# One retention layer with its MLP on eight cores: a new order of reads and spreads in the opening, and of row sums, U's end, z and the MLP's first units behind the keys

**Profile.** The page is one execution under the profiler, slowest core; times in us unless marked ns, Lnnn a source line. Parts: engine busy times, 40 slices in busy tenths (PEclk is TensorE's granted clock), DMA queues, the critical chain, the costliest instruction groups (busy, mean ns, idle before and its releaser), DMA issues.

```text
span 387.1 us, 5039 instructions; the slowest of 8 cores (383.5 to 387.1 us)
## 1 busy us (share of the span) xinstructions
PE 364.7 (94%) x1870; PEld 294.5 (76%) x1870; DVE 295.9 (76%) x384; ACT 213.6 (55%) x306; POOL 37.3 (10%) x37
## 2 busy tenths in 40 slices
PE   3898999999999999999999999989999999999992
PEld 2676767787788887899788877767876888888882
DVE  2256664794669999856999459989969999798874
ACT  4465242440002466856612249977559996987942
POOL 0102000056313540000000000011000000000000
PEclk9999999999999999999999999999999999999997
DMA  8999975134897799999899947999999999999901
GB/s 185 339 328 328 332 239 164 54 128 143 276 321 193 235 297 313 338 340 328 265 293 341 350 160 199 312 317 298 340 330 345 305 317 328 348 328 317 336 35 55
DMA packets 29053, 104.54 MB, mean 270 GB/s; under 512 B 3490, under 2 KB 3618, under 8 KB 28900
## 3 DMA queue, kind: packets, MB, share of 16 engines
q1 hardware_dynamic: 28516, 102.83, 82.5%
q0 software_dynamic: 368, 1.31, 1.1%
q10 hardware_dynamic: 144, 0.07, 0.1%
HBM read 103.67 MB, written 0.52 MB: 269 GB/s over the span
## 4 chain that ended last, share of the span: by engine, by line
PE 53%; issue 26%; DVE 11%; ACT 2%; POOL 1%; POOLq 0%; DVEq 0%; ACTq 0%
PE bank L1147 15%; PE bank L1148 15%; PE bank L1149 15%; DVE wsplit L754 5%; PE bank L1374 4%; DVE bank L1012 1%; PE bank L1198 1%; DVE ut L754 1%; PE bank L1215 1%; DVE z L1031 1%; PE bank L1171 1%; DVE zt L754 1%; POOL o_sq L454 1%; PE bank L1384 1%; PE bank L1206 1%
## 5 line engine op out<-in xcount | busy, mean ns | idle before, releaser
L503 ACT ACTIVATE wsplit<-stage 128x1024 fp32r<-128x1024 f32 x55 | 56.2, 1060 | 68.3 <-DMA stage<-weights_in 36.8
L754 DVE TENSOR_TENSOR wsplit<-stage,wsplit 128x1024 fp32r<-128x1024 f32 x55 | 69.3, 1303 | 12.3 <-ACT wsplit L503 11.9
L1147 PE MATMUL bank<-xt,wsplit 128*128 128x512 f32 x128 | 52.1, 407 | 1.5 <-DVE xt L825 1.5
L1148 PE MATMUL bank<-xt,wsplit 128*128 128x512 f32 x128 | 50.0, 391 | 0.0
L1149 PE MATMUL bank<-xt,wsplit 128*128 128x512 f32 x128 | 49.9, 390 | 0.0
L754 DVE TENSOR_TENSOR wsplit<-mlp_stage,wsplit 128x1024 fp32r<-128x1024 f32 x31 | 35.9, 1220 | 1.1 <-ACT wsplit L503 1.1
L503 ACT ACTIVATE wsplit<-mlp_stage 128x1024 fp32r<-128x1024 f32 x31 | 31.3, 1060 | 2.2 <-PE bank L1149 2.1
L1147 PEld LDWEIGHTS bank<-xt,wsplit 128*128 128x128 f32 x128 | 24.0, 188 | 9.9 <-DVE xt L825 3.1
L754 DVE TENSOR_TENSOR wsplit<-rows_stage,wsplit 128x1024 fp32r<-128x1024 f32 x23 | 27.3, 1219 | 1.4 <-ACT wsplit L503 1.2
L1149 PEld LDWEIGHTS bank<-xt,wsplit 128*128 128x128 f32 x128 | 24.0, 188 | 5.3
L1148 PEld LDWEIGHTS bank<-xt,wsplit 128*128 128x128 f32 x128 | 24.1, 188 | 4.3
(11 more groups left out here) (190 smaller groups left out, 747.3 us busy)
## 6 DMA issues: line engine op xcount, KB each, us to landing
stage<-weights_in SPq DMA_DIRECT2D x55, 512.0 KB, 9.5
mlp_stage<-weights_in SPq DMA_DIRECT2D x31, 512.0 KB, 17.7
stage<-mod_in SPq DMA_DIRECT2D x29, 512.0 KB, 9.3
rows_stage<-weights_in SPq DMA_DIRECT2D x23, 512.0 KB, 15.8
stage<-xtok_in SPq DMA_DIRECT2D x8, 512.0 KB, 10.7
zt_stage<-weights_in SPq DMA_DIRECT2D x8, 512.0 KB, 10.7
keys_stage<-mod_in SPq DMA_DIRECT2D x6, 512.0 KB, 19.4
x_stage<-weights_in SPq DMA_DIRECT2D x6, 512.0 KB, 11.6
```

The source lines that it names most:

```text
L503: act.activation(split_part(s, 0), staged_unit(p), ACT.Copy).then_inc(hi_made, 1)
L754: return v.tensor_tensor(into, value, high.bitcast(F32), ALU.subtract)
L1147: mm(into, stationary(0), moving(0), start=start, stop=False)
L1148: mm(into, stationary(0), moving(1), start=False, stop=False)
```

**Starting point.**

| | before |
|---|---|
| time, median of 3 runs | 388.37 us (388.36 to 388.55) |
| the profiled execution's own time | 389.0 us |
| its span, the slowest of 8 cores | 387.1 us (the cores: 383.5 to 387.1) |
| busy share PE, PEld, DVE, ACT, POOL | 94%, 76%, 76%, 55%, 10% |
| PE busy | 364.7 us in 1870 matmuls |
| chain of waits: PE, issue, DVE, ACT, POOL | 53%, 26%, 11%, 2%, 1% |
| DMA moved | 104.54 MB, mean 270 GB/s |

**Computes.**

```python
cond = jax.nn.silu(c)
mod = cond @ ada_w[l] + ada_b[l]
sh1, sc1, gt1, sh2, sc2, gt2 = [m[:, None, :] for m in jnp.split(mod, 6, axis=-1)]
h = rms_norm(x, norm_mix_g[l]) * (1.0 + sc1) + sh1
y = retention(h, ret_w_in[j], ret_w_out[j])
x = x + (1.0 + gt1) * y
h = rms_norm(x, norm_mlp_g[l]) * (1.0 + sc2) + sh2
x = x + (1.0 + gt2) * squared_relu_mlp(h, mlp_w1[l], mlp_w2[l])
return rms_norm(x, final_norm_g)

def retention(h, w_in, w_out):        # 4 heads, keys 256 wide, values 512 wide
    q, k, v, g = jnp.split(h @ w_in, [RET_QK, 2 * RET_QK, 2 * RET_QK + RET_V], axis=-1)
    ...                               # rotate q and k, scores with decay, o = scores @ v
    o = rms_norm(o).reshape(b, s, RET_V).astype(h.dtype)
    return (jax.nn.silu(g) * o) @ w_out
```

**Modification.** In the opening both ScalarE and VectorE read the turned x, square it and make diagonals in another order, and TensorE turns tile 7 in two parts with keys between. The sums over tokens are made in two parts, with two products of token tile 0 between them. The last two token tiles run panel by panel together. The shifted sums are made by ScalarE ahead, into a buffer of three, and gain and shift of U are one operation of VectorE. The mean of the heads' squares and its inverse root are made for two heads at once, with units of weights split between. One more unit of the MLP is split ahead of the rest of h2. (One line of semaphore names is left out of the diff.)

```diff
@@ -204,8 +204,12 @@
                 zt_stage = sb("zt_stage", [P, 4, UNIT], into=first)
             zt = sb("zt", [P, 2, VT, P], F32R, into=b_late)
             with ExitStack() as first:
-                qt = sb("qt", [P, 2 * HEADS, P], into=first)
-                table = sb("table", [P, HEADS, P], into=first)
+                with ExitStack() as early:
+                    qt = sb("qt", [P, 2 * HEADS, P], into=early)
+                    table = sb("table", [P, HEADS, P], into=early)
+                with ExitStack() as late:
+                    shifted_sums = sb("shifted_sums", [P, 3, HALF], into=late)
+                sb("shifted_sums_pad", [P, 3, HALF], into=first)
                 gate = sb("gate", [P, HEADS, DV], into=first)
             hid_t = sb("hid_t", [P, 2, 2 * KT, P], F32R, into=b_late)
             with ExitStack() as first:
...
@@ -476,9 +480,9 @@
             pool.wait_ge(unit_used, through(("x", TT - 1)))
             pool.dma_start(x_own[:, :], xtok[0]).then_inc(late_in, 16)
-            for h in range(HEADS):
-                pool.wait_ge(o_mean, h + 1)
-                inverse_root(o_sq[:, 2, h:h + 1], o_sq[:, 1, h:h + 1]).then_inc(o_scale, 1)
+            for pair in range(2):
+                pool.wait_ge(o_mean, pair + 1)
+                inverse_root(o_sq[:, 2, 2 * pair:2 * pair + 2], o_sq[:, 1, 2 * pair:2 * pair + 2]).then_inc(o_scale, 1)
             pool.dma_start(gfin_row[:, :], gfin).then_inc(gfin_in, 16)
             pool.wait_ge(x1_sum, 1)
             inverse_root(x_sq[:, 0, 3:4], x_sq[:, 0, 2:3]).then_inc(x1_scale, 1)
@@ -561,10 +565,10 @@
             h_high(0, 0)
             read_mod1(1)
             square(4)
+            read_x(4)
             h_high(1, 0)
+            read_x(5)
             square(5)
-            read_x(4)
-            read_x(5)
             square(7)
             read_x(6)
             read_x(7)
@@ -637,33 +641,36 @@
                         last = act.activation(sc[:, 0, tile, chunk(h)], s, ACT.Copy, scale=col[:, h, tile:tile + 1])
                 last.then_inc(sc_hi, 1)
+            def shift_sums(j):
+                if j >= 3:
+                    act.wait_ge(u_made, j - 2)
+                act.activation(shifted_sums[:, j % 3, :], rowsum[:, :], ACT.Copy, scale=shifts[:, 0, j:j + 1]).then_inc(sums_shifted, 1)
             for n in range(8):
                 score_high(n)
             act.wait_ge(rowsum_done, 1)
             act.activation(rowsum[:, :], bank[ROWSUM_BANK][:, :], ACT.Copy).then_inc(rowsum_read, 1)
-            for i in range(2, TT):
+            split_hi(("x", 2))
+            act.wait_ge(rowsum_read, 1)
+            act.wait_ge(sc_masked, HEADS)
+            for j in range(3):
+                shift_sums(j)
+            for i in range(3, TT):
                 split_hi(("x", i))
-            weights_hi(W_V, 5)
-
-            def u_gain(j):
-                if j < KT - 1:
-                    act.wait_ge(u_done, j + 1)
-                else:
-                    act.wait_ge(unit_used, through(("x", TT - 1)))
-                b = bank[U_BANKS[j]][:, :]
-                act.activation(b, b, ACT.Copy, scale=gains[:, 0, j:j + 1]).then_inc(u_gained, 1)
+            weights_hi(W_V, 4)
             def u_high(j):
-                act.wait_ge(u_shifted, j + 1)
+                act.wait_ge(u_made, j + 1)
                 act.activation(ut[:, 0, j, :], bank[U_BANKS[j]][:, :], ACT.Copy).then_inc(u_hi, 1)
-            u_gain(0)
-            for j in range(1, KT):
-                u_gain(j)
-                u_high(j - 1)
-                if j >= 4:
-                    weights_hi(W_V + 5 + j - 4, 1)
+            for j in range(KT - 1):
+                u_high(j)
+                if j + 3 < KT:
+                    shift_sums(j + 3)
+            weights_hi(W_V + 4, 1)
             u_high(KT - 1)
+            weights_hi(W_V + 5, 4)
             def o_square(h):
                 act.wait_ge(unit_used, through(("w", W_V + V_ORDER.index((h // 2, KT - 1)))))
@@ -692,7 +699,7 @@
             for n in range(2):
                 act.wait_ge(x1_made, n + 1)
                 act.activation(x1n[:, half(n)], x1[:, half(n)], ACT.Square, accum_out=x_sq[:, 0, n:n + 1]).then_inc(x1_squared, 1)
-            weights_hi(W_MLP + 2, 1)
+            weights_hi(W_MLP + 2, 2)
             act.wait_ge(mods2_done, 3)
             def h2_high(j):
                 act.wait_ge(h2_made[j // 4], j % 4 + 1)
@@ -729,7 +736,7 @@
             for i, (kind, b) in enumerate(MLP_ORDER):
                 for kt in range(KT):
-                    if (i, kt) >= (0, 3):
+                    if (i, kt) >= (0, 4):
                         split_hi(mlp_unit(i, kt))
                     if (i, kt) == (0, 5):
                         gate_row(1, (5, 2), gate2)
@@ -851,10 +858,10 @@
             h_low(1, 0)
             read_x(5)
             square(6)
+            read_x(6)
             norm_diagonals(1)
-            read_x(6)
+            norm_diagonals(2)
             read_x(7)
-            norm_diagonals(2)
             make_h(0, 1)
             make_h(1, 1)
             h_low(0, 1)
@@ -1002,32 +1009,38 @@
             for i in range(1, TT):
                 token_unit(i)
             bias_step(GT2, gt2_sum)
-            weights_lo(W_V, 5)
-
-            def u_shift(j):
-                dve.wait_ge(u_gained, j + 1)
-                if j == 0:
-                    dve.wait_ge(rowsum_read, 1)
+            weights_lo(W_V, 4)
+            def make_u(j):
+                if j < KT - 1:
+                    dve.wait_ge(u_done, j + 1)
+                else:
+                    dve.wait_ge(unit_used, through(("x", TT - 1)))
+                dve.wait_ge(sums_shifted, j + 1)
                 b = bank[U_BANKS[j]][:, :]
-                v.scalar_tensor_tensor(b, rowsum[:, :], shifts[:, 0, j:j + 1], b, ALU.mult, ALU.add).then_inc(u_shifted, 1)
+                v.scalar_tensor_tensor(b, b, gains[:, 0, j:j + 1], shifted_sums[:, j % 3, :], ALU.mult, ALU.add).then_inc(u_made, 1)
             def u_low(j):
                 dve.wait_ge(u_hi, j + 1)
                 low(ut[:, 1, j, :], bank[U_BANKS[j]][:, :], ut[:, 0, j, :]).then_inc(u_read, 1)
-            u_shift(0)
+            make_u(0)
             for j in range(1, KT):
-                u_shift(j)
+                make_u(j)
                 u_low(j - 1)
-                if j >= 4:
-                    weights_lo(W_V + 5 + j - 4, 1)
+            weights_lo(W_V + 4, 1)
             u_low(KT - 1)
+            weights_lo(W_V + 5, 4)
+            def mean_outputs(pair):
+                heads = slice(2 * pair, 2 * pair + 2)
+                dve.wait_ge(o_squared, 2 * pair + 2)
+                v.tensor_scalar(o_sq[:, 1, heads], o_sq[:, 0, heads], 1.0 / DV, EPS, ALU.mult, ALU.add).then_inc(o_mean, 1)
             def make_z(h):
-                dve.wait_ge(o_squared, h + 1)
-                v.tensor_scalar(o_sq[:, 1, h:h + 1], o_sq[:, 0, h:h + 1], 1.0 / DV, EPS, ALU.mult, ALU.add).then_inc(o_mean, 1)
-                dve.wait_ge(o_scale, h + 1)
+                dve.wait_ge(o_scale, h // 2 + 1)
                 v.scalar_tensor_tensor(z[:, h, :], bank[V_BANKS[h]][:, :], o_sq[:, 2, h:h + 1], gate[:, h, :], ALU.mult, ALU.mult)\
                     .then_inc(z_made, 1)
@@ -1035,19 +1048,25 @@
                 dve.wait_ge(zt_hi, h + 1)
                 low(zt[:, 1, 4 * h:4 * h + 4, :], four(bank[Z_BANKS[h]][:, :]), zt[:, 0, 4 * h:4 * h + 4, :]).then_inc(zt_read, 1)
-            weights_lo(W_V + 9, 7)
+            weights_lo(W_V + 9, 6)
+            mean_outputs(0)
+            weights_lo(W_V + 15, 1)
             dve.wait_ge(gated, HEADS)
             make_z(0)
             make_z(1)
-            weights_lo(W_OUT, 2)
+            weights_lo(W_OUT, 1)
             zt_low(0)
+            weights_lo(W_OUT + 1, 1)
             zt_low(1)
-            weights_lo(W_OUT + 2, 2)
+            weights_lo(W_OUT + 2, 1)
+            mean_outputs(1)
+            weights_lo(W_OUT + 3, 1)
             make_z(2)
             make_z(3)
-            weights_lo(W_OUT + 4, 3)
+            weights_lo(W_OUT + 4, 2)
             zt_low(2)
             zt_low(3)
+            weights_lo(W_OUT + 6, 1)
             dve.wait_ge(mod_cols_done, 1)
             columns = bank[SC2_BANK][:, 0:2 * P].rearrange("p (c g q) -> p c g q", c=2, q=QUAD)[:, :, :, 0]
@@ -1098,7 +1117,9 @@
                 if j:
                     h2_low(j - 1)
             weights_lo(W_MLP + 2, 1)
-            for j in range(3, KT):
+            h2_low(3)
+            weights_lo(W_MLP + 3, 1)
+            for j in range(4, KT):
                 h2_low(j)
             def hidden_low(b):
@@ -1159,9 +1180,9 @@
             pe.wait_ge(setup_done, 1)
             pe.wait_ge(consts_in, 32)
-            def turn_x(i):
+            def turn_x(i, halves=(0, 1)):
                 pe.wait_ge(*arrived(POS["xt", i]))
-                for n in range(2):
+                for n in halves:
                     j = 2 * i + n
```

(53 more changed lines are left out.)

**Estimate beforehand.** TensorE was taken to bound the kernel nearly everywhere, so closed holes reach the end: 2.5 us in the opening plus 3.3 us behind the keys, 5.8 us off 388.4, gives 382.6 us, range 380.9 to 386.0.

**After the run.** The edit saved 1.6% of the run time.

| | before | after |
|---|---|---|
| time, median | 388.37 us (388.17 to 388.55, 4 runs) | 382.23 us (381.44 to 382.62, 4 runs) |
| ratio, 95% interval | | 0.9839 (0.981 to 0.9868) |
| span of the slowest core in the profiled execution | 387.1 us (core 0) | 379.6 us (core 6) |
| spans of the 8 cores | 383.5 to 387.1 us | 377.9 to 379.6 us |
| PE busy | 364.7 us, 94% | 362.2 us, 95% |

The kernel is 6.1 us faster. The page after shows nearly the same work: PE and ACT have the same counts (ACT's eight passes of U's gain became eight shifted sums), and the four small operations on the heads' means and the four on their roots became two on DVE and two on POOL. Some executions, of the kernel before too, show the cores of one or both dies at a lower granted clock (0.81 to 0.94 instead of 0.99) and take 4 to 13% longer; all ratios here leave them out.

A forecast was written before the change was run, and what follows sets the result against it.

The forecast's parts named there:

- The opening: In the opening TensorE idles twice, 2.92 us; reads ahead of squares and earlier spreads were to recover 2.5 us.
- The hole behind ScalarE's late read of x: Second half of a turn of x: 1.43 us waiting for ScalarE's read behind two squares, closed by reading first.
- The other one, for the first h of the second half: At the keys: 1.49 us waiting for the last diagonals and spreads, shortened by moving both spreads one product earlier.
- the hope that, with the first hole gone, the work behind it comes earlier too: In the opening: closing the first hole also brings diagonals and spreads earlier, part of the 2.5 us.
- The scores' hole: Behind the keys: TensorE's 0.55 us wait for the last low scores, covered by two products of tile 0.
- the holes behind the keys: Waits for low scores, U's low part, z, z's low part and an MLP unit: 3.3 of 3.61 us recovered.
- U's end and z: Waits of 0.60 us for U's low part, 0.83 for z and 0.82 for z's low part, all to close.
- the other half of the reason given for U's hole: At U's end: ScalarE's gain passes leaving the panels' chain helps close the 0.60 us wait for U's low part.
- The MLP's unit: In the MLP: moving one unit closes its 0.81 us low-part hole and opens about 0.3 us at the next.
- More from VectorE's freed time: Beyond the summed holes, some further gain could come from VectorE's freed time; no size given.
- The loss to the weights' transfers in the MLP: Some gain may be lost where weights' DMA, at share 0.89 with TensorE full, falls behind the earlier start; unsized.
- The slower outcome: Fifth V unit split only behind U's end delays following splits, DMA returns the opening's gain: 389.6 us; chance slower 0.05.

**Why the prediction was right in its time and wrong in some of its reasons.**

**The main cause.** The change takes 6.1 us off 388.4 because it closes holes in TensorE's work ahead of stretches in which TensorE runs full, and each closed hole reaches the end. Cut at starts of matmuls, the gain on a core that no late transfer disturbs is 2.2 us in the keys (109.8 to 107.6 us), 0.8 us between the first score and U's last product, 2.7 us from there to the MLP (56.1 to 53.4 us), 0.55 us in the MLP (91.45 to 90.9): 6.25 us. The median core of the profiled execution kept 5.7 of it. With the opening's part alone the keys' stretch fell by the same 2.2 us and the others stayed; with all but the opening, the reverse. In stretches the parts add. The sum was forecast at 5.8 us; it came so close in part by luck, as the opening gave 0.3 us less than forecast and everything behind it 0.75 us more.

**The opening, forecast at 2.5 us, gave 2.2.** The hole behind ScalarE's late read of x, 1.43 us, closed, as forecast. The other one, for the first h of the second half, went from 1.49 to 0.79 us, by 0.70 us, which is the one product (three matmuls at 0.23 us) that moved behind the last spread. A step that failed is the hope that, with the first hole gone, the work behind it comes earlier too and shortens the second hole. The last spread and the key product that waits for its result both come earlier by the first hole, so the distance between them stays 3.1 us (TensorE, core 0, before and after):

```profile
35.71 0.60 PE L1181 MATMUL bank<-norms,ones 128*128 128x128 f32 x4
```
```profile
30.99 0.60 PE L1202 MATMUL bank<-norms,ones 128*128 128x128 f32 x4
```

The key products start at 38.80 us before and at 34.09 us after.

**The scores' hole, forecast at 0.55 us, gave 0.8.** Two of U's products, moved ahead of the second half of the row sums, cover it, as forecast. The gain stood at 61.3 us for the stretch (62.1 before) with z put back and with U's end put back, so it is theirs. A hole costs more than the idle time in its row. Starts of matmuls lie 0.23 us apart but the bars are 0.39 us long, so 0.16 us of a stall hides in the bar before it, and the next one follows 0.34 instead of 0.23 us later. The 0.60 us ahead of the values cost 0.87, and another stall of 0.32 us showed no idle time at all. The Trainium skill (Perfetto Trace Analysis, Tensor Engine Instruction) says that the end of a TensorE instruction in a profile is estimated and not observed. The trace fits that, with overlapping bars, and starts are the safer measure. This is why the holes behind the keys, 3.61 us in their rows and forecast at 3.3, were worth 4.05 us in the stretches, although a new one of 0.29 us opened.

**U's end and z, forecast at 2.25 us together, gave 2.7, and the prediction named the wrong cause for most of it.** Before, TensorE waited 0.60 us for U's low part, 0.83 us for z and 0.82 us for z's low part. The prediction said that one mean for two heads, with low parts between, closes both z holes by ending VectorE's idling on GpSimd. With z put back as it was, and the rest of the change in, the kernel took 381.99 us, as little as the whole change, and the stretch from U to the MLP 53.5 us instead of 53.4. VectorE still idled twice for 0.7 us on GpSimd, and it did not matter. That both z holes closed was right; the reason given for it was not, and that the sum held all the same is luck. What made z late was a queue of low parts in front of it: before, VectorE came to the mean of head 0 at 252.02 us, out of 5.76 us of splitting, 1.5 us after the squares of that head were done. With z put back in the changed kernel, the same five low parts end before the squares, VectorE idles 1.13 us for them, and the hole at z is gone. The order of the last two token tiles does most of this: of the 4.0 us by which VectorE is through those low parts earlier, counted from U's last matmul, the order gives 3.3 and the single operation 0.7. Panel by panel they end every 1.36 us instead of every 0.68, and VectorE, which needs 1.3 us for each, makes them while TensorE still works on U. With the tiles in the old order, and the single operation of gain and shift kept, the stretch was 54.8 to 54.9 us; with gain and shift in two passes and the tiles panel by panel it was 53.4. So the other half of the reason given for U's hole, that ScalarE's gain passes leave the chain, carries nothing of the result while the tiles run panel by panel. These two kernels kept the new z and the new places of the value units' splits; that the tile order alone is enough with the old z is worked out from VectorE's rows and was not run.

The new z is not without force, only without use here: with all of U's end put back and the new z kept, the stretch was 54.6 to 54.7 us against 56.1 with neither. Which part of the new z does it there, the mean moved ahead of one low part, the one mean for two heads or the low parts between, was not told apart. In this stretch the new z is worth 1.5 us without the new end of U, the new end of U is worth 2.7 without it, and both together 2.7. The two remedies treat one delay, and the prediction gave each a hole of its own.

**The MLP's unit**, split earlier, closed its hole of 0.81 us and opened 0.29 us at the next, as forecast, and gave 0.55 us.

**What did not come.** More from VectorE's freed time: the holes at the output weights, 0.17 and 0.54 us before, are 0.24 and 0.50 us after, as VectorE is behind again there after the second pair of heads. The loss to the weights' transfers in the MLP: TensorE stays full there at a DMA share of 0.90. A late transfer did cost some cores up to 1.3 us elsewhere, ahead of the scores (below). The slower outcome, with the fifth value unit late: its low part starts at 227.99 us on core 0, 1.7 us behind U's last matmul (226.29), and is needed only after four units of 1.37 us each. That danger was real, though: with the tiles in the old order and the rest of the change kept, TensorE waited 0.77 us for that very unit. The 389.6 us given for this outcome were not added up from anything, and no run came near them.

**What stays open.** In the profiled execution after, four of eight cores take 36.3 to 37.1 us from the last key product to the first score instead of 35.8, three of them with a wait of 0.2 to 1.0 us for the low part of a gate unit at 162 to 164 us. With the opening alone no core has it, and of the forty cores of the other five kernels only one (36.2 us); before, one core took 36.1 us. In the two worst cores the trace shows a late transfer. ScalarE on core 6:

```profile
156.98 1.06 ACT L507 ACTIVATE wsplit<-z_stage 128x1024 fp32r<-128x1024 f32 x1 [1.79 <-DMA z_stage<-weights_in]
```

The transfer of this unit is issued 17.4 us behind the last key product in every core of all eight kernels, so the change does not move it. From issue to ScalarE's pass it took 9.7 and 10.3 us in those two cores, 6.4 to 9.2 us in the kernel before. Why these transfers were slower in that execution is not shown. And the opening alone was timed 3.1 us faster (2.4 to 3.8), where its stretches show 2.2.

**What to carry to other kernels.**

Where the bound engine waits on a helper, look at what the helper was doing when its own input came ready. If it came out of a queue of other work, shortening its chain at that point treats the symptom. Spreading the work that filled the queue, here by finishing accumulations one at a time through the last two rounds, removes it. Two remedies for one delay don't add; try each without the other before giving both a price. And price a hole on TensorE by the distance between starts, not by the idle time in its row.

**What the runs showed of the hardware.**

TensorE's first 512-column matmul after a stall is followed 0.31 to 0.34 us later by the next, instead of 0.23 us, at a granted clock of 1.00, the level of 2.4 GHz; in these kernels that adds about 0.1 us to a hole in a row of such matmuls. The same step of 0.31 to 0.32 us also stands behind the 128-column turns, without any stall (247.29 to 247.61 us with z put back). A stall of 0.25 us showed in the rows only as a longer step between starts. A weight unit of 512 KB that was asked for at the same point of the program took 6.2 to 10.3 us until ScalarE split it, over the 64 cores of eight kernels.
